# Writing the residual into its PSUM banks inside the first expert step instead of in the routing

### What does this kernel compute?

```python
h = h + y @ w_out[l]
h = h + moe(rmsnorm(h, g_ffn[l]), w_r[l], b_r[l], w1[l], b1[l], w2[l], b2[l])
gate = jax.nn.sigmoid(rmsnorm(h, g_ple[l]) @ w_pg[l] + b_pg[l])
h = h + gate * (p[l] @ w_pp[l])

# moe: every expert e adds its weighted output
hdn = xt @ w1[e] + b1[e]
gate = jnp.minimum(hdn[:, :D_FF_EXPERT], SWIGLU_LIMIT)
up = jnp.clip(hdn[:, D_FF_EXPERT:], -SWIGLU_LIMIT, SWIGLU_LIMIT)
act = (up + 1.0) * gate * jax.nn.sigmoid(SWIGLU_ALPHA * gate)
out = out + combine[:, e:e + 1] * (act @ w2[e] + b2[e])
```

### What does the change do?

`residual_in` is no longer called in the routing. It is called once, for all four banks, in the first step, after that step's w1 matmuls and ahead of its scatter. Its last matmul counts a new semaphore, and `load_ahead`, which overwrites what `residual_in` reads, waits for that and is issued between the refills of (step 2, area piece 0) and (step 2, area piece 1). The amount of work and of bytes is the same.

```diff
@@ sync engine
-            sp.wait_ge(gathered, 1)
-            load_ahead((blocks * PERIOD + (NE + PERIOD + LAST - 1)) % NE)
...
             for r in range(1, PERIOD):
                 for j in range(2 if r == 1 else 0, QUADS):
+                    if (r, j) == (2, 1):
+                        sp.wait_ge(residual_set, 1)
+                        load_ahead((blocks * PERIOD + (NE + PERIOD + LAST - 1)) % NE)
                     refill(0, 0, r, j, 2 if in_halves(QUADS * r + j) else 1)
@@ tensor engine
                         for t in range(2):
-                            pe.matmul(residual(b)[:, t * P:(t + 1) * P], h[:, t, b * P:(b + 1) * P], ident[:],
-                                      start=(b == b0 and t == 0), stop=False, skip_group_check=True)
+                            ins = pe.matmul(residual(b)[:, t * P:(t + 1) * P], h[:, t, b * P:(b + 1) * P], ident[:],
+                                            start=(b == b0 and t == 0), stop=False, skip_group_check=True)
+                ins.then_inc(residual_set, 1)
 
             wait_nT(1, TURN_BANKS.index(4))
-            residual_in(IDLE_BANKS[0])
             wait_nT(1, KD - 1)
...
             pe.wait_ge(top_ready, 1)
-            residual_in(IDLE_BANKS[1])
@@ step, after the w1 matmuls
                 if started:
+                    residual_in(range(RESIDUAL, RESIDUAL + KD // 2))
                     pe.wait_ge(wpickT_ready, 1)
                     scatter()
```

More of the change, by code:

```diff
@@ L314, in decode_step @@
         y_right_ready = sem("y_right_ready")
+        residual_set = sem("residual_set")
         y_right_final = sem("y_right_final")
```

### Where does the old version spend its time?

The page is one execution under the profiler, slowest core; times in us unless marked ns, Lnnn a source line. Parts: engine busy times, 40 slices in busy tenths (PEclk is TensorE's granted clock), DMA queues, the critical chain, the costliest instruction groups (busy, mean ns, idle before and its releaser), DMA issues.

```text
span 1071.9 us, 15299 instructions
## 1 busy us (share of the span) xinstructions
PE 1023.2 (95%) x6326; PEld 458.8 (43%) x6326; DVE 314.1 (29%) x826; ACT 176.4 (16%) x297; POOL 17.9 (2%) x26
## 2 busy tenths in 40 slices
PE   8999999999999999999999999999999999999997
PEld 7873543334433333333333333333333333334466
DVE  5773642222122222221222122222222212222243
ACT  2631411111011111110110011111110111011134
POOL 0200200000000000000000000000000000000001
PEclk9999999999999999999999999999999999999999
DMA  9976899999999999999999999999999999999941
GB/s 302 372 294 273 311 384 429 432 431 429 430 430 432 435 430 432 430 432 432 430 430 434 432 433 430 433 432 434 432 432 430 430 433 430 430 429 427 426 161 41
DMA packets 24919, 426.90 MB, mean 398 GB/s; under 512 B 4064, under 2 KB 5088, under 8 KB 9784
## 3 DMA queue, kind: packets, MB, share of 16 engines
q1 hardware_dynamic: 24888, 426.45, 94.3%
HBM read 424.61 MB, written 1.43 MB: 397 GB/s over the span
## 4 chain that ended last, share of the span: by engine, by line
PE 64%; DMA 33%; DVE 1%; SPq 1%; issue 0%; ACT 0%; ACTq 0%; DVEq 0%
DMA ring<-in_w 32%; PE bank L1652 25%; PE bank L1696 15%; PE bank L1274 4%; PE bank L1491 3%; PE bank L1532 3%; PE bank L1768 3%; PE bank L1353 3%; PE bank L1678 1%; DMA w_in<-in_w_in 1%; PE bank L1506 1%; SPq L358 1%; PE bank L1522 1%; PE bank L1629 1%; PE bank L1543 1%; PE bank L1439 1%
## 5 line engine op out<-in xcount | busy, mean ns | idle before, releaser
L1652 PE MATMUL bank<-ring,xgT 128*64 128x512 f32 x2040 | 461.5, 608 | 32.0 <-DMA ring<-in_w 31.6
L1652 PEld LDWEIGHTS bank<-ring,xgT 128*64 128x64 f32 x2040 | 150.3, 140 | 325.9 <-issue 270.9
L1696 PE MATMUL bank<-ring,actT 128*64 128x512 f32 x1024 | 232.7, 596 | 0.7 <-issue 0.7
L1148 DVE TENSOR_SCALAR gmin<-bank 128x512 f32<-128x512 f32 x32 | 22.1, 692 | 366.3 <-PE bank L1652 366.3
L1696 PEld LDWEIGHTS bank<-ring,actT 128*64 128x64 f32 x1024 | 69.1, 136 | 122.5 <-issue 118.7
L696 ACT ACTIVATE sig<-gmin 128x512 f32<-128x512 f32 x32 | 20.2, 630 | 425.7 <-DVE gmin L1148 425.7
L1078 DVE TENSOR_TENSOR xgT<-bank,vecT 128x512 f32<-128x512 f32 x32 | 22.1, 692 | 185.1 <-PE bank L1506 183.7
L706 ACT ACTIVATE y_part<-bank,y_share 128x512 bf16<-128x512 f32 x31 | 21.3, 687 | 227.2 <-PE bank L1696 227.2
L1491 PE MATMUL bank<-x_parts,pick 128*64 128x512 bf16 x372 | 52.0, 387 | 0.0
L1172 DVE SCALAR_TENSOR_TENSOR y<-bank,y_share,y_part 128x512 f32<-128x512 f32 x31 | 23.3, 750 | 84.7 <-ACT y_part L706 84.7
L1274 PE MATMUL bank<-nT,w_in 128*128 128x264 f32 x192 | 44.0, 388 | 1.0 <-DMA w_in<-in_w_in 1.0
(11 more groups left out here) (308 smaller groups left out, 705.4 us busy)
## 6 DMA issues: line engine op xcount, KB each, us to landing
ring<-in_w SPq DMA_DIRECT2D x79, 4096.0 KB, 38.9
ring<-in_w SPq DMA_DIRECT2D x33, 2048.0 KB, 13.6
w_in<-in_w_in SPq DMA_DIRECT2D x3, 2048.0 KB, 14.7
w_out<-in_w_out SPq DMA_DIRECT2D x1, 4096.0 KB, 25.4
w_pg<-in_w_pg SPq DMA_DIRECT2D x4, 1024.0 KB, 26.3
w_in<-in_w_in SPq DMA_DIRECT2D x3, 512.0 KB, 8.0
h<-in_x_prompt SPq DMA_DIRECT2D x1, 1024.0 KB, 9.7
w_pp<-in_w_pp SPq DMA_DIRECT2D x1, 1024.0 KB, 9.7
```

Of the source, the lines that this page charges most:

```text
L1148: dve.tensor_scalar(gmin[:], bank[0][:], LIMIT, None, ALU.min).then_inc(gmin_ready, 1)
L1652: ins = pe.matmul(in_fours(bank[part][r, :]), xgT[:, (k % FOUR) * W1_QUADS + k // FOUR, :], rows_of_half(w, part, m), start=False, stop=final,
L1696: ins = pe.matmul(bank[2][CAP * m:CAP * (m + 1), :], actT[:, half:half + CAP], pair[:, c:c + HALF], start=(f == 0), stop=(f == FF // P - 1 ...
```

### What were the times without the change?

| what | value |
|---|---|
| time, median of 3 runs (lowest to highest) | 1070.56 us (1070.37 to 1072.27) |
| the profiled execution's own time | 1073.64 us |
| its span | 1071.9 us |
| PE busy | 1023.2 us (95%) |
| PEld / DVE / ACT busy | 458.8 / 314.1 / 176.4 us |
| DMA | 426.90 MB, mean 398 GB/s |
| chain that ended last, by engine | PE 64%, DMA 33% |
| idle of PE ahead of the w1 matmuls (L1652), ended by the ring's DMA | 31.6 us |
| granted clock of TensorE, mean | 0.985 |

### What happened to the run time?

The edit hardly moved the run time (+0.49%).

The changed kernel takes 1077.45 us (median of 6 runs, 1076.11 to 1078.99), the kernel before 1071.99 us in its 6 runs beside them (1070.37 to 1074.53). The ratio is 1.0049, with a 95% interval of 1.0038 to 1.0061, so 5.3 us slower, 4.1 to 6.5 us (1072 times the ratio less one). The forecast was 1074.6 us: the direction was right, and the time lies above the range. The profiled execution of after took 1078.6 us, and its span is 1076.9 us.

What follows compares the result with a forecast made beforehand. The weight stream, full from about 160 us, was taken to set the pace: 1070.56 - 0.1 (routing) + 4.1 (first step) = 1074.6 us, 8 times in 10 between 1072.8 and 1076.0.

Steps and rivals of the forecast that it cites:

- The stream of weights sets the pace, and the end moves as its restart moves.: From about 160 us the weight DMA is full at 432 GB/s; a 4.1 us later restart moves the end equally.
- No later slack repays it: After the w2 refill the stream is full to the end, so its 4.1 us slip stays.
- The first step gets 4.1 us more.: Between the first step's w1 and scatter, the added bursts make everything behind them on PE 4.1 us later.
- The slot loaded ahead costs nothing in either place.: 1 MB, 2.4 us, leaves the pause before the first refill for that before the w2 refill, at no cost.
- The routing gives back about 0.1 us.: Both 2.05 us bursts ran in VectorE's shadow, so removing them from the routing saves about 0.1 us.
- The sum.: For the whole kernel: 1070.56 - 0.1 + 4.1 = 1074.6 us.
- The named way to "no slower": Stream only slow before the w2 refill; moving 1 MB repays 2.4 us: about 1072.2 us, chance 0.12 within 0.2%.

Runs made afterwards that it cites:

- delay alone: The kernel before with 16 more identity matmuls between the first step's w1 and scatter, residual and load ahead unmoved: ratio 1.0029, 3.1 us slower (1.8 to 4.3).
- delay threefold: The kernel before with 48 added identity matmuls between the first step's w1 and scatter, residual and load ahead unmoved: ratio 1.0087, 9.3 us slower (6.0 to 12.8).

### Why was the prediction right in direction and too low in size?

The routing is the stage that picks each token's experts, and it opens with the router's products. Behind it every expert step multiplies by its weight w1, scatters, and multiplies by its weight w2; the weights come by DMA into a ring of slots, each of which is refilled once TensorE is done with it. The change moved `residual_in`, two bursts of matmuls, from the routing to the place between the first step's w1 and its scatter.

The main cause of the slowdown is that work which had been free in the routing was put where the stream of weights waits for TensorE: 3.8 us of it ahead of the first w2, whose slots are what the DMA needs next. With matmuls of the same size put there, and nothing else changed, the kernel took 3.1 us more (1.8 to 4.3). A second, smaller cause is that TensorE, idle in the routing now, lost half its clock, and the first w1 came 1.1 us later. Together they made the first w2 4.9 us later; by the last w1 the trace has 4.2 us of it, and the kernel took 5.3 us more (4.1 to 6.5).

- "The stream of weights sets the pace, and the end moves as its restart moves." This held. With 3.8 us of matmuls on the identity put between w1 and the scatter, and nothing else changed, the kernel took 3.1 us more (1.8 to 4.3); with three times as many, the first w2 came 10.9 us and the last w1 10.3 us later. From 500 to 900 us the DMA moved 432 GB/s before and 431 GB/s after the change. "No later slack repays it" may have been a little too strong: in four of five traces with a later first w2, 0.6 to 0.9 us of the delay were gone by the last w1, in one nothing. Whether that is slack or the spread of the stream's rate (0.1% of 860 us is 0.9 us) was not settled.
- "The first step gets 4.1 us more." This was near enough: as one burst of 32 passes in place of two of 16 it took 3.84 us, and the first w2 came 3.8 us later behind the first w1.
- "The slot loaded ahead costs nothing in either place." This is the transfer of 1 MB that has to wait until `residual_in` has read `h`. With the delay in the first step, the kernel took 2.8 us more with the late load and 3.1 us with the early one, so it held as far as these times can tell. With the load alone moved, the time was 1.5 us higher (0.3 to 2.7), which leaves a cost of up to about 1 us open, but the first w2 was at the same 33.03 us and the last w1 0.3 us sooner after the router's products; the load had gone from one pause of the stream into another.
- "The routing gives back about 0.1 us." This step failed. That VectorE's work covered both bursts was read rightly: without them TensorE idled for 2.44 and 1.76 us, and `pick` was no earlier. But the bursts did a second thing: they kept TensorE busy. Without them the granted clock fell from 1.00 to 0.50 in 121 to 126 us, six of the matmuls that gather the step's tokens took 0.48 to 0.51 in place of 0.36 us, and the four that add the bias b1 took 0.99 in place of 0.64 us. The first w1 started 12.22 us after the router's products, not 11.09: the routing took 1.1 us more instead of giving back 0.1. Two runs show it from both sides. With the residual written in both places, the clock stayed at 1.00, the first w1 came at 11.08 us, and the kernel took 2.8 us more than before, not 5.3. With the residual left out altogether, 4.1 us less work, the clock fell in the same way, the first w1 came at 12.25 us, and the kernel took 1.0 us more (-0.3 to 2.3). The page "TensorE: Matmul & The Clock Gate" of the Trainium skill says, in "Part 1: The HAM clock gate (the "warmup" mystery)", that the throttled state is the default and activity releases it; by that rule the forecast should have asked what an emptied routing does to the clock, and the traces agree with it.
- The sum. On the base of 1070.56 us the forecast was +4.0 us, and the measured difference +5.3 us. At the first w2 the routing's term is off by 1.2 us (+1.1 in place of -0.1) and the burst's by -0.3 us (3.8 in place of 4.1). How much of the 1.1 us reaches the end is open: by the last w1 it was 0.6 us with the residual left out, and 0.4 us between the change and the residual in both places. Another part of the 5.3 us may be chance, as the clock falls in the last step in some executions and not in others, which is worth 1.7 us (see below). The rest of the miss in the absolute time is the base: the kernel before took 1071.99 us in the runs beside the change, 1.4 us more than the median that the forecast started from. With that base the forecast's own +4.0 us would have given 1076.0 us, the very end of the range; what came on top, of which the misread routing is the part that the runs identify, put 1077.45 us outside it.
- The named way to "no slower" was that the stream is only slow and not starved ahead of the w2 refill, so that moving the load of 1 MB later repays 2.4 us. The runs speak against it. With the load alone moved the kernel took 1.5 us more (0.3 to 2.7) and not 2.4 us less. With the delay alone the stream fell to 87 GB/s in 150 to 155 us, and with three times the delay to 5 GB/s in 155 to 160 us, so TensorE can starve it there.

### What carries over to other kernels?

Before work is moved out of a stretch in which an engine waits anyway, ask what it kept going: on TensorE, 4.1 us of "free" matmuls held the clock at 1.00, and taking them out alone brought the first w1 1.16 us later, though the kernel's own time moved by no more than its noise (+1.0, -0.3 to 2.3). In a kernel that a stream of weights paces, price a move by what it does to the first refill that the stream has to wait for; a delay there was carried to the end nearly whole, while 1 MB of transfer moved from one pause to another left the first w2 where it was and the last w1 within 0.3 us. A step that is called free should be checked in the PEclk column as well as in the idle times.

### What did the runs show of the hardware?

The clock fell in the routing after TensorE had been idle for about 2 us: in the changed kernel its last matmul before the gap ended at 117.77 us, and the granted clock was 0.80 on average in 119.5 to 120 us and 0.50 from there to 126.5 us. It stayed low through the short burst at 120.2 us and the gather, and came back after some 4 us of gather, b1 and w1 matmuls.

The clock can also fall in the last step, behind two idle times of 0.69 and 0.73 us that are alike in all traces, and there it does so in some executions alone. The timeline of before, where it did not:

```profile
1018.86 0.74 PE L1678 MATMUL bank<-ident,gmin 128*128 128x128 f32 x4 [0.69 <-DVE gmin L1158]
1020.34 3.65 PE L1696 MATMUL bank<-ring,actT 128*64 128x512 f32 x16 [0.73 <-issue]
```

And that of after, where it did, with one of its windows:

```profile
1022.19 0.75 PE L1679 MATMUL bank<-ident,gmin 128*128 128x128 f32 x4 [0.69 <-DVE gmin L1159]
1023.67 5.35 PE L1697 MATMUL bank<-ring,actT 128*64 128x512 f32 x16 [0.73 <-issue]
```

```profile
1024.00:1028.00 4.00, 4.00 (x13) 1.42 (x11) 0.00 (x0) 0.00 (x0) 0.00 (x0) 0.57 1.02 409
```

The same 16 matmuls take 5.35 in place of 3.65 us, in the traces of after, of the residual in both places and of the residual left out, and not in the other four. Nothing hides these 1.7 us: from the last w1 to the last w2 it is 13.1 us in those three traces and 11.4 us in the four, and all seven take 44.5 to 44.7 us from there to the end. It fits how the times scatter: of 34 further runs of the kernel before, 7 with a mean granted clock of 0.987 took 1070.8 us on average, 15 with 0.985 or 0.986 took 1072.4, and 12 with 0.983 or 0.984 took 1074.2. The three traced executions with the fall are in the group of the lowest clock of their own kernel (0.983 with the residual in both places, 0.980 for the two kernels that also lose the clock in the routing), and the four without it are at 0.985. So the fall seems to part the lowest group from the middle one; one execution of each kernel was traced, and what parts the middle from the highest no trace shows. In the runs beside each other 3 of the 6 of the change were in its lowest group (1078.1 to 1079.0 us) and 3 above it (1076.1 to 1076.8 us).

Comparing each group with the same group of the kernel before takes this chance out (average difference in us, number of runs in brackets; with the residual left out all three clocks are 0.003 lower than before, for the fall in the routing, and the groups are matched by their order; the threefold delay is compared with the 7 runs of the kernel before beside it):

| kernel | lowest clock | middle | highest |
|---|---|---|---|
| residual in both places | +4.0 (3) | +3.0 (6) | +3.5 (3) |
| load later | +0.8 (7) | +0.1 (3) | +1.7 (2) |
| delay alone | +3.5 (1) | +3.7 (5) | +3.8 (4) |
| residual left out | +1.1 (4) | +0.5 (3) | +1.5 (5) |
| delay threefold | - | +9.9 (3) | +10.1 (1) |

The groups are small, but the delay alone comes out at 3.5 to 3.8 us, close to the 3.8 us by which its first w2 is later, and three times the delay at 9.9 to 10.1 us of 10.9. The 1.5 us of the later load shrinks in two of three groups; 7 of its 12 runs were in the lowest one, against 12 of 34 before. This scatter makes differences of 1 us hard to time here, and it is why the stages were read from the traces.

In the long middle the clock's falls seem to cost little: it is 0.97 on average in 500 to 900 us, while the stream keeps 431 to 432 GB/s. The page "DMA: Bandwidth & Descriptors" of the Trainium skill puts the ceiling of the fabric at 435.2 GB/s, in "Where 436 GB/s comes from", and gives there about 358 GB/s as the limit of one core from HBM, which is 716 GB/s of a stack shared by two cores. The traces agree with the first figure, as the long mean lies just below it. The second didn't bind here: one core ran, and its 432 GB/s are weights read from HBM.
